# Output sums of a product-key expert layer kept in PSUM over eight blocks of V instead of four

## What was changed

A group has eight blocks instead of four, and a turn of the loop sixteen. `x` no longer has a buffer of its own: it takes the place of the half of `v_hi` and `v_lo` that the last group but one leaves free, and is loaded when TensorE has finished that group. The buffer for squares becomes a part of `v_raw`. The ring of gathered rows has four places instead of eight. GpSimd's loop is unrolled: it reads the index columns directly rather than from a copy per turn, starts two gathers ahead of the first block, then after each block issues the two gathers of the next one, and no longer waits at the end of a turn for the last gather. TensorE multiplies the first group block by block for four of the tiles, and then the other two tiles; all later groups run tile by tile as before.

```diff
--- before.py
+++ after.py
@@ -50,7 +50,7 @@
 TD = T - GT * P
 GQ = GT * SLOTS
 GRING, GBATCH = 4, 16
-VRING = 8
+VRING = 4
 PIECE = 64
 N_PIECE = TD // PIECE
 EPS = 1e-6
@@ -1831,11 +1831,13 @@
 
 
 
-    NB = 4
+    NB = 8
+    GBATCH = 32
     TURN = 2 * NB
     N_TURN = NBLK // TURN
     BANKS = 2 * (TT - GT)
     DOTS = GQ // NBLK
+    AHEAD = 2
 
     def rows_of(k):
 
@@ -1844,23 +1846,26 @@
     assert TURN * DOTS == GBATCH
     with ExitStack() as ctx:
         sb, ps, sem = ctx_tools(nc, ctx)
-        x, y = sb("x_again", [P, TT, D]), sb("y_ffn", [P, TT, D])
-        squares = sb("fn_sq", [P, D])
+        y = sb("y_ffn", [P, TT, D])
         sums, var, root, inv, tmp = (sb(f"fn_{n}", [P, TT]) for n in ("sum", "var", "root", "inv", "tmp"))
         v_raw = sb("xv_raw", [P, 2, D])
-        v_hi, v_lo = sb("xv_hi", [P, 2, NB, D], F16), sb("xv_lo", [P, 2, NB, D], F16)
+        squares = v_raw[:, 0, :]
+        with ExitStack() as halves:
+            hsb, _, _ = ctx_tools(nc, halves)
+            v_hi, v_lo = hsb("xv_hi", [P, 2, NB, D], F16), hsb("xv_lo", [P, 2, NB, D], F16)
+        x_all = sb("x_again", [P, 2 * TT, D])
+        x = [x_all[:, t if t < TT // 2 else t + TT // 2, :] for t in range(TT)]
         gate = sb("xv_gate", [P, 2, N_PIECE, 2, PIECE])
         act_g = sb("xv_act", [P, 4, TD])
         v_scaled = sb("xv_scaled", [P, 2, D])
         a_hi, a_lo = sb("xa_hi", [P, 2, NB, TD], F16), sb("xa_lo", [P, 2, NB, TD], F16)
-        row_idx = sb("gv_idx", [P, GBATCH], U32)
         g_row = sb("gv_row", [P, VRING, D])
         out = [ps(f"xo{i}", [P, BANK]) for i in range(8)]
         v_in, gate_in = [sem(f"xv_in{i}") for i in range(2)], [sem(f"xg_in{i}") for i in range(2)]
         act_in = [sem(f"xa_in{i}") for i in range(4)]
         gated, ahi_made, alo_made, vhi_made, vlo_made, mixed, added = (
             sem(f"xo_{n}") for n in ("gated", "ahi", "alo", "vhi", "vlo", "mixed", "added"))
-        idx_copied, g_added, freed = sem("gv_idxc"), sem("gv_added"), sem("gv_freed")
+        g_added = sem("gv_added")
         v_taken = sem("xo_vtaken")
         zeroed, x_in, squared, var_made, root_made, step, x_made, stored = (
             sem(f"fn_{n}") for n in ("zero", "xin", "sq", "var", "root", "step", "xm", "st"))
@@ -1886,16 +1891,26 @@
                         .then_inc(act_in[k % 4], 16)
 
             turns(sp, N_TURN, turn)
-            sp.dma_start(x[:, :, :], scratch["x_mid"].rearrange("(b p) d -> p b d", p=P)).then_inc(x_in, 16)
+            sp.wait_ge(mixed, (2 * N_TURN - 1) * BANKS)
+            x_rows = scratch["x_mid"].rearrange("(b p) d -> p b d", p=P)
+            for half in range(2):
+                sp.dma_start(x_all[:, half * TT:half * TT + TT // 2, :],
+                             x_rows[:, half * TT // 2:(half + 1) * TT // 2, :]).then_inc(x_in, 16)
             for t in range(TT):
                 sp.wait_ge(x_made, t + 1)
-                sp.dma_start(result[t * P:(t + 1) * P, :], x[:, t, :]).then_inc(stored, 16)
+                sp.dma_start(result[t * P:(t + 1) * P, :], x[t]).then_inc(stored, 16)
             sp.wait_ge(stored, 16 * TT)
 
         @block.gpsimd
         def _(pool):
+            def gather(q_):
+
+                behind(pool, g_added, q_ - VRING + 1)
+                nc.gpsimd.indirect_dma_start(g_row[:, q_ % VRING, :], None, dram["w_v"][0],
+                                             bass.IndirectOffsetOnAxis(expert[:, q_:q_ + 1], 0)) \
+                    .then_inc(g_in[q_ % VRING], 16)
+
             def turn(it):
-                nc.gpsimd.tensor_copy(row_idx[:, :], expert[:, bass.ds(it * GBATCH, GBATCH)]).then_inc(idx_copied, 1)
                 for k in range(TURN):
                     n = it * TURN + k
                     s, b, par = k % 2, k % NB, k // NB
@@ -1910,20 +1925,13 @@
                     g = gate[:, (k // 2) % 2, :, k % 2, :]
                     a = act_g[:, k % 4, :].rearrange("p (a t) -> p a t", t=PIECE)
                     nc.gpsimd.tensor_tensor(a, a, g, ALU.mult).then_inc(gated, 1)
-                    if k == 0:
-                        pool.wait_ge(idx_copied, it + 1)
-                    for j in rows_of(k):
-
-
-                        behind(pool, g_added, it * GBATCH + (j - VRING + 1))
-                        pool.sem_inc(freed, 1)
-                        nc.gpsimd.indirect_dma_start(g_row[:, j % VRING, :], None, dram["w_v"][0],
-                                                     bass.IndirectOffsetOnAxis(row_idx[:, j:j + 1], 0)) \
-                            .then_inc(g_in[j % VRING], 16)
-
-                pool.wait_ge(g_in[VRING - 1], it * (16 * GBATCH // VRING) + 16 * GBATCH // VRING)
-
-            turns(pool, N_TURN, turn)
+                    for q_ in range(n * DOTS + AHEAD, min((n + 1) * DOTS + AHEAD, GQ)):
+                        gather(q_)
+
+            for q_ in range(AHEAD):
+                gather(q_)
+            for it in range(N_TURN):
+                turn(it)
 
         @block.scalar
         def _(act):
@@ -1949,33 +1957,45 @@
                     else:
                         act.wait_ge(added, BANKS * (2 * N_TURN - 1) + 2 * (t - GT + 1))
                     behind(act, squared, t)
-                    nc.scalar.activation(squares[:, :], y[:, t, :], ACT.Square, accum_out=sums[:, t:t + 1]) \
+                    nc.scalar.activation(squares, y[:, t, :], ACT.Square, accum_out=sums[:, t:t + 1]) \
                         .then_inc(squared, 1)
                 act.wait_ge(var_made, b + 1)
                 nc.scalar.activation(root[:, tiles], var[:, tiles], ACT.Sqrt).then_inc(root_made, 1)
 
         @block.tensor
         def _(pe):
+            def block_of(g, par, t, b):
+                tile = par * (TT - GT) + t
+                rows = slice(t * P, (t + 1) * P)
+                if b == 0:
+
+                    behind(pe, added, g * BANKS + 2 * t - 6)
+                for a, v, first, last in ((a_hi, v_hi, b == 0, False), (a_hi, v_lo, False, False),
+                                          (a_lo, v_hi, False, b == NB - 1)):
+                    for half in range(2):
+                        mm = nc.tensor.matmul(out[2 * (tile % 4) + half][:, :], a[:, par, b, rows],
+                                              v[:, par, b, half * BANK:(half + 1) * BANK],
+                                              start=first, stop=last)
+                        if last:
+                            mm.then_inc(mixed, 1)
+
             def turn(it):
                 for par in range(2):
                     g = it * 2 + par
+                    if isinstance(it, int) and it == 0 and par == 0:
+
+                        for tiles in (range(4), range(4, TT - GT)):
+                            for b in range(NB):
+                                pe.wait_ge(alo_made, b + 1)
+                                pe.wait_ge(vlo_made, b + 1)
+                                for t in tiles:
+                                    block_of(g, par, t, b)
+                        continue
                     pe.wait_ge(alo_made, g * NB + NB)
                     pe.wait_ge(vlo_made, g * NB + NB)
                     for t in range(TT - GT):
-                        tile = par * (TT - GT) + t
-                        m = g * BANKS + 2 * t
-
-                        behind(pe, added, m - 6)
-                        rows = slice(t * P, (t + 1) * P)
                         for b in range(NB):
-                            for a, v, first, last in ((a_hi, v_hi, b == 0, False), (a_hi, v_lo, False, False),
-                                                      (a_lo, v_hi, False, b == NB - 1)):
-                                for half in range(2):
-                                    mm = nc.tensor.matmul(out[2 * (tile % 4) + half][:, :], a[:, par, b, rows],
-                                                          v[:, par, b, half * BANK:(half + 1) * BANK],
-                                                          start=first, stop=last)
-                                    if last:
-                                        mm.then_inc(mixed, 1)
+                            block_of(g, par, t, b)
 
             turns(pe, N_TURN, turn)
 
@@ -2043,8 +2063,8 @@
                 for t in range(tiles.start, tiles.stop):
                     ch.wait(nc.vector.scalar_tensor_tensor(y[:, t, :], y[:, t, :], inv[:, t:t + 1], gate_row[:, :],
                                                            ALU.mult, ALU.mult))
-                    dve.wait_ge(x_in, 16)
-                    nc.vector.tensor_tensor(x[:, t, :], x[:, t, :], y[:, t, :], ALU.add).then_inc(x_made, 1)
+                    dve.wait_ge(x_in, 32)
+                    nc.vector.tensor_tensor(x[t], x[t], y[:, t, :], ALU.add).then_inc(x_made, 1)
 
             for b in range(len(batches)):
                 mean(b)
```

## The program it belongs to

```python
def peer_ffn(h, w_query, sub_keys, w_u, w_v):
    ...
    def chunk(args):
        hc, ec, gc = args                      # ec: 128 experts of each token, of 16384
        u = jnp.take(w_u, ec, axis=0)
        a = jax.nn.gelu(jnp.einsum('cd,ced->ce', hc, u)) * gc
        vv = jnp.take(w_v, ec, axis=0)
        return jnp.einsum('ce,ced->cd', a, vv)
    ...
# in reference(), for the one layer:
        y = peer_ffn(h, w_query[l], sub_keys[l], w_u[l], w_v[l])
        x = x + gt2 * rmsnorm(y, g_post_ffn[l])
```

## The kernel as it stood

| quantity | value |
|---|---|
| median of 3 runs | 3467.03 us (3455.15 to 3502.91) |
| profiled execution: its own time | 3503.11 us |
| profiled execution: span | 3502.0 us |
| TensorE matmul busy | 3072.7 us (88% of the span) |
| VectorE busy | 2292.1 us (65%) |
| GpSimd busy | 1656.1 us (47%) |
| ScalarE busy | 1202.9 us (34%) |
| mean granted TensorE clock | 0.928 of full speed |

### One profiled run, no edit

One profiled execution on the slowest core, in us unless ns is written; L12 is line 12 of the kernel. 1 busy time (PEld: TensorE's weight loads), 2 busy tenths in 40 slices (PEclk: granted clock), 3 DMA queues, 4 the chain that ended last, 5 costly groups with the idle time before them and its releaser, 6 DMA issues. The chain is left out here.

```text
span 3502.0 us, 48774 instructions
## 1 busy us (share of the span) xinstructions
PE 3072.7 (88%) x16720; PEld 1700.1 (49%) x16720; DVE 2292.1 (65%) x4018; ACT 1202.9 (34%) x1614; POOL 1656.1 (47%) x1008
## 2 busy tenths in 40 slices
PE   8679897978897999999998988839999889899997
PEld 3335555854344666665565655414444333334443
DVE  0514443437115678787998986658878777878888
ACT  1112222332113434444665664223333323333332
POOL 0310000002001344435666655768788878878783
PEclk9788998579898999999999999979999999999999
DMA  9221322021324455655998989888788877878785
GB/s 367 74 80 44 80 53 66 16 87 67 96 84 137 132 187 185 206 176 197 327 331 309 334 309 346 307 272 272 251 266 274 275 252 250 279 247 282 254 277 193
DMA packets 345493, 721.64 MB, mean 206 GB/s; under 512 B 31056, under 2 KB 177872, under 8 KB 339088
## 3 DMA queue, kind: packets, MB, share of 16 engines
q1 hardware_dynamic: 265840, 431.38, 35.8%
q0 software_dynamic: 79520, 288.53, 25.5%
HBM read 588.62 MB, written 131.20 MB: 206 GB/s over the span
## 5 line engine op out<-in xcount | busy, mean ns | idle before, releaser
L1381 PE MATMUL x_s<-h_hi,xu_hi 128*128 128x384 f16 x2048 | 673.8, 329 | 28.1 <-issue 17.8
L1382 PE MATMUL x_s<-h_lo,xu_hi 128*128 128x384 f16 x2048 | 673.4, 329 | 0.0
L1383 PE MATMUL x_s<-h_hi,xu_lo 128*128 128x384 f16 x2048 | 673.3, 329 | 0.0
L1974 PE MATMUL xo<-xv_hi,xa_hi 128*128 128x512 f16 x1536 | 470.4, 389 | 149.5 <-DVE xa_lo L2001 137.2
L2008 DVE SCALAR_TENSOR_TENSOR y_ffn<-gv_row,g_coef,y_ffn 128x1024 f32<-128x1024 f32 x256 | 477.0, 1863 | 186.8 <-DMA gv_row<-in_w_v,gv_idx 178.1
L1564 POOL TENSOR_TENSOR xu_lo<-xu_scaled,xu_hi 128x1024 f16<-128x1024 f32 x128 | 308.2, 2408 | 477.5 <-ACT xu_scaled L1478 477.2
L1636 DVE CUSTOM_DVE_ANT_0 g_junk<-g_row,h_rows 128x1024 f32<-128x1024 f32 x256 | 379.6, 1496 | 181.0 <-DMA g_row<-in_w_u,g_idx 177.5
L1974 PE MATMUL xo<-xv_lo,xa_hi 128*128 128x512 f16 x1536 | 469.0, 388 | 0.0
L1974 PE MATMUL xo<-xv_hi,xa_lo 128*128 128x512 f16 x1536 | 468.1, 387 | 0.0
L1586 POOL DMA_INDIRECT g_row<-in_w_u,g_idx x256 | 329.6, 1287 | 108.2 <-issue 53.6
L1920 POOL DMA_INDIRECT gv_row<-in_w_v,gv_idx x256 | 335.7, 1311 | 58.7 <-issue 52.9
(11 more groups left out here) (248 smaller groups left out, 4536.9 us busy)
## 6 DMA issues: line engine op xcount, KB each, us to landing
xu_raw<-in_w_u_turned SPq DMA_DIRECT2D x128, 512.0 KB, 6.1
xv_raw<-in_w_v SPq DMA_DIRECT2D x128, 512.0 KB, 6.3
acts<-x_act SPq DMA_DIRECT2D x128, 384.0 KB, 4.8
gates<-x_arena SPq DMA_DIRECT2D x48, 1024.0 KB, 9.1
xv_gate<-gates SPq DMA_DIRECT2D x64, 768.0 KB, 7.9
xv_act<-acts SPq DMA_DIRECT2D x128, 384.0 KB, 7.5
w_ada_ring<-in_w_ada SPq DMA_DIRECT2D x12, 2048.0 KB, 9.9
wq_raw<-in_w_query SPq DMA_DIRECT2D x16, 512.0 KB, 4.0
```

The lines of the kernel that those rows point to most:

```text
L1381: nc.tensor.matmul(score[s][half][:, :], u_hi[:, s, c, :], h_hi[:, c, cols], start=(c == 0), stop=False)
L1382: nc.tensor.matmul(score[s][half][:, :], u_hi[:, s, c, :], h_lo[:, c, cols], start=False, stop=False)
L1383: mm = nc.tensor.matmul(score[s][half][:, :], u_lo[:, s, c, :], h_hi[:, c, cols], start=False, stop=(c == KD - 1))
L1974: mm = nc.tensor.matmul(out[2 * (tile % 4) + half][:, :], a[:, par, b, rows], v[:, par, b, half * BANK:(half + 1) * BANK], start=first, st ...
```

## Measured

Run time went down by 3.2%.

The changed kernel took 3366.97 us (median of 4 runs, 3346.66 to 3380.17) against 3477.51 us for the kernel before (median of 4 runs, 3455.15 to 3502.91). The ratio is 0.9675, with a 95% interval from 0.9581 to 0.9769.

A forecast was written before the change was run, and what follows sets the result against it. The prediction took TensorE and GpSimd, waiting for each other by turns, to bound the last stage. 70 us saved over 14 groups minus 26 lost at the start gave 44 less: 3423 us, 8 in 10 between 3380 and 3475.

The forecast's parts named there:

- What bounds the stage: Last stage, from about 2320 us: TensorE and GpSimd wait for each other by turns, 72 us per eight blocks.
- TensorE waits for `a_lo`: Last stage before: TensorE's wait for a group's last a_lo, 137.2 us with the first filling included.
- The pitch: Last stage, time per eight blocks: 67 us instead of 72, saving 14 x 5 = 70 us.
- The 6 us of filling: Within the 67 us: estimated 6 us to fill a group's first block through ScalarE, GpSimd and VectorE.
- What the standstill is worth: GpSimd's wait for the batch's last gather, once in eight blocks, 73.9 us in all, is taken away.
- The halved additions: VectorE's PSUM additions in the last stage fall from 240.6 us to about 120.
- The loss at the start: Group 1 waits for eight more blocks: sixteen blocks done at about 2525 instead of 2499, a loss of 26 us.
- The end: End of the last stage: stays as it was, no change in time.
- The special first group: Start of the last stage: group 0 is multiplied as its blocks come, but group 1 must wait for eight more.
- `x` at the end: End of the last stage: x has a whole group's matmuls, over 60 us, to come back in.
- The strongest way to the other side: Four row buffers, two gathers ahead: about 8 us latency stalls VectorE, then GpSimd, every block; pitch 74, time near 3520 us.

## Afterwards

### Why the prediction was wrong

The main cause of the measured gain is that the gathers are issued one block ahead of their use. The last stage is 95.5 us shorter. With the kernel before and only the new order of gathers the stage was 119.6 us shorter (1188.6 to 1069.0, the whole at a ratio of 0.967, the same as the full change's 0.9675); with that same kernel and nothing ahead it was 14.5 us shorter. The reach ahead is the 105.1 us between these two.

The forecast was 44 us less, 3423 us and a range from 3380 to 3475; measured were 3366.97 us, below the range. Point by point:

- **What bounds the stage.** The prediction had TensorE and GpSimd wait for each other, and did not count VectorE. This is the step of its mechanism that failed: that picture holds for the kernel after, where TensorE idles 0.5 us and GpSimd about 1.0 us at each group, and not for the kernel before. In the last stage before, VectorE was busy for 938.9 us and waited 178.1 us for gathered rows, together 1117.0 of 1188.6 us. The gathers were issued in the block that added them and took 6.2 us (median) to land; VectorE sat through that time, came late with `a_lo`, and TensorE waited for it, ScalarE for TensorE's buffer and GpSimd for ScalarE. The line "TensorE waits for `a_lo`" was read as a wait for GpSimd's chain, when its own releaser was VectorE. TensorE's weight loads also waited 64.3 us for VectorE to empty PSUM banks, and not at all with only the order of gathers changed.
- **The pitch.** This is the term of the sum that was mis-sized. It was put at 67 us for eight blocks, from 57.4 of GpSimd's work, 3 of gaps and an estimated 6 for filling a group's first block, just above the 64.7 us that TensorE worked in such a stretch before. From the start of TensorE's group 1 (2387.47) to that of the last (3269.06), 14 groups took 62.97 us each. The work and the gaps are there (56.98 us busy in a window of 63). The 6 us of filling are not: GpSimd waited for ScalarE 42.0 us in the whole stage, 2.6 for eight blocks and only about 1.0 of that at a group's start, and ScalarE for a buffer 11.0 us. TensorE needed less than was taken too: 62.3 us for a group from the third on, at a granted clock of 1.00, where the 64.7 had been read at 0.95. Before, groups of four started 35.57 us apart (2355.12 to 3422.18 in 30 steps), 71.1 for eight blocks, about the 72 of the prediction. From the seventeenth block to the end of the run it was 1005.6 us before and 893.3 after: 112.3 us less where 70 were forecast.
- **What the standstill is worth.** The prediction took GpSimd's wait for the batch's last gather, 73.9 us, as time that its removal would give back in part. Removed without gathering ahead, it gave 14.5 us together with the index copy and the unrolling. Put back into the kernel that gathers ahead, it cost 30.4.
- **The halved additions.** They were counted (240.6 to 126.6 us), rightly, but nothing of them shows once the rows arrive in time: VectorE, busy for 862.7 of 1069.0 us with only the order of gathers changed, has slack by then. The rest of the diff, with the old order of gathers, gave 42.4 us; on top of the new order it costs 24.1 (1069.0 to 1093.1).
- **The loss at the start.** It was put at 26 us. TensorE came to its seventeenth block 183.1 us into the stage before (2496.44 - 2313.35) and 199.8 us into it after (2452.19 - 2252.42): a loss of 16.7. With the 112.3 us of the pitch this makes up the 95.5.
- **The end.** It was taken as unchanged, and after the last matmul it is (15.0 us before, 14.1 after). What the longer group costs shows against the kernel with groups of four and the same gathers: from the start of the last `v_lo` to the end of the run it is 83.4 us with groups of eight (3262.1 to 3345.5) and 53.2 us with groups of four (3268.5 to 3321.7), 30.2 more, because a whole group's matmuls follow the last block. GpSimd's own way through the 128 blocks is 6.5 us shorter with eight (999.3 against 1005.8), and 30.2 - 6.5 is the 24 us by which the full change is behind.
- **The special first group.** The prediction gave it no gain, rightly: without it the stage took 1092.0 us, with it 1093.1.
- **`x` at the end.** It costs nothing, as predicted: its loads are issued at 3268.6, the first use is at 3282.9, and VectorE has no wait for them.
- **The strongest way to the other side.** It was that a ring of four with two ahead would let each gather's latency stall VectorE in every block. A gather's latency does stall VectorE, but in the other kernel: the old one had that stall, 178.1 us of it in 100 waits, and the new one has none. The latency was put at about 8 us and is 6.2 in the median. GpSimd waited for a free place in the ring once, for 2.3 us.

The whole differs by 110.5 us in the medians and the stage by 95.5 in the profiled executions. The remaining 15 lie within the spread of the runs (47.8 us before, 33.5 after). The fastest executions on record differ by 98.8 us (3445.48 and 3346.66).

### What to carry to other kernels

Before a stage is called bound by one pair of engines, add up for each engine its busy time and its waits for data: here VectorE was busy or waiting for a gather for 94% of the stage (1117.0 of 1188.6 us), TensorE busy for 87%, and taking away VectorE's wait shortened the stage by 105.1 us where taking away GpSimd's gave 14.5 at most. Add up again after the change: with the rows early, TensorE and GpSimd had almost no slack. A load that is issued in the step that uses it puts its whole latency there; issued one step earlier, with a ring of four and not eight, it cost nothing here. Longer groups between two buffers are paid for after the last block, by the longer last group: 30.2 us here, with 6.5 us gained on the way.

### What the runs showed of the hardware

- Instructions of VectorE that read two operands from SBUF stretch beside GpSimd's elementwise ones: `a_lo` took 940 to 960 ns alone and 2263 ns in the mean beside them. Being late can so make an engine slower as well. The same 128 `a_lo` took 214.9 us before and 126.4 with the gathers ahead, the row additions 477.0 and 484.5.
- In identical code, between 600 and 800 us, TensorE's granted clock was 0.63 in the profile of before and 0.60 and 0.64 in two of the experiments (none ahead, and the full change with the old gathers), 0.83 in the one with the standstill put back, and 0.91 to 0.92 in the other three. The stage behind it began between 1032.9 and 1095.7 us. The three low ones are the three kernels that gather in the block of use; nothing in these runs says why, and a comparison by span alone could have put up to 62.8 us down to the wrong cause.
- A group of 288 matmuls took 64.9 us when it was TensorE's first after a wait (at 2387.47) and 62.3 at the end of the run (at 3269.06), with a granted clock of 0.80 in the window ahead of the first and 1.00 in the steady part. In the kernel before, after a wait of 7.34 us, a pair of matmuls took 1.03 to 1.06 us, at a granted clock of 0.52 (2569 to 2574, nearly all at the lower level of 1.2 GHz), and 0.60 us after that, at 1.00 (2.4 GHz). So a wait of TensorE costs more than its own length: over the stage its groups took 1046.1 us from first to last matmul before and 1002.8 with the gather order alone, waits for PSUM banks included.
